# First modulation columns of a streaming encoder layer loaded by contraction rows, with the modulation dealt to three engines

## The chip, the cores and the metric

One core of one Trainium2 chip runs the whole program in one launch. The metric is device time in microseconds (us), the median of several runs. Before the change it is 1027.61 us (three runs, 1024.23 to 1028.01). The engines are TensorE (PE; its weight loads are PEld), VectorE (DVE), ScalarE (ACT), GpSimd (POOL) and SyncE (SP), which only issues transfers; a q behind a name (SPq, ACTq) is that engine's row of transfer issues. All data is 32-bit float.

## The reference, cut to what matters

One layer works on 256 prompt tokens and 64 sample tokens, 320 rows of width 1024. What the change touches is the head of the layer:

```python
mod = jax.nn.silu(c) @ p['w_cond'] + p['b_cond']            # w_cond: 1024 x 6144
shift_m, scale_m, gate_m, shift_f, scale_f, gate_f = jnp.split(mod, 6, axis=-1)
h = layer_norm(x) * (1 + scale_m[:, None]) + shift_m[:, None]
proj = h @ p['w_in']                                        # w_in: 1024 x 8208
(qa, ka, va, ga, lra, qb, kb, vb, gate_a, gate_b) = jnp.split(proj, IN_OFFSETS, axis=-1)
```

`c` has one row for the prompt and one for the sample. The first 2048 columns of `w_cond` give `shift_m` and `scale_m`, without which no projection can start. Then follow gated linear attention on qa, ka, va, stick-breaking attention on qb, kb, vb, a merge, and a mixture of 32 experts whose weights are most of the bytes.

## The kernel before, in words

**Products.** A matrix product is made of three: both operands are split into a rounded part (`hi`) and the rest (`lo`), and PE adds hi x hi, lo x hi and hi x lo over eight blocks of 128 contraction rows (`three`, lines 1143 to 1155; the three products are lines 1150 to 1152). One call of `feat` makes 128 output columns of `w_in` for all 320 tokens. Its group goes to one of three banks in turn (`PROJ_BANKS`); `free_bank` waits until ACT has taken the group three before it.

**Weights.** `w_in` comes in chunks of 512 columns (2 MB), which serve four groups. `projection_groups` lists groups and chunks (`DENSE`). Two places, ring0 and ring1, are used in turn; one chunk, the first half of va, has a place of its own, `extra`. SP issues the chunks in one order (line 436 on), sorted by when the place comes free, and waits for `consumed`: the last group that reads what lies there. So the chunks go qa to ring0, ka to ring1, va's first half to extra, va's second half to ring0 when qa is done, qb's first half to ring1 when ka is done, and from then on each into the place of the chunk before the last.

**Splitting the weights.** For projection n, ACT casts 128 columns to the `hi` part (`high(n)`, line 824), and POOL subtracts (`rest`, line 599) to get the `lo` part. ACT takes a finished group out of its bank (`take`) and then at once casts three projections ahead:

```python
act.wait_ge(*arrived(i))            # in high(n): the chunk that projection n reads
...
if n in PROJECTIONS:                # at the end of take()
    high(PROJECTIONS.index(n) + 3)
```

Groups of va are also turned by PE; each turn (`vat`) is one more group, PE makes it behind the next va group, and ACT takes it in `extras()`, behind the cast that `take` ends with. ACT's order for va is thus: take va1, cast the first part of va's second half, take vat0, take va2, and so on. The group va3 goes into the bank that vat0 leaves.

**The head.** The first 2048 columns of `w_cond` come as four chunks of 512 columns, all contraction rows, in the order 0, 2, 1, 3 (`COND_ORDER`), into ring0, ring1, ring2 (later the place of the `hi` part) and `cond_slot`. For each, `cond_rows` makes the two rows of products (32 products of 128 columns, line 1101), ACT copies them out, `cond_turn` turns them (line 1109) and ACT puts them into `mod`. After two chunks the first half of `h`, blocks 0 to 3, can be modulated; after four chunks the second half. DVE makes even blocks: scale and shift (line 1699, prompt and sample apart), the cast to hi (1702) and the rest (1704). ACT makes scale, shift and cast of odd blocks (799, 802), POOL their rest (609). PE then makes the low-rank group `lra`, block by block as they come, with dummy products between (`idle_products`, line 1091), and after four more of these the first projection, qa0.

Of the kernel before, what the change touches and what calls it, by code (L numbers as in the profile page):

```python
# [15 lines left out]
F32 = mybir.dt.float32  # L16
# [3 lines left out]
ALU = mybir.AluOpType  # L20
# [37 lines left out]
ROW_BANKS = (7, 2, 6)  # L58
COND_ORDER = (0, 2, 1, 3)

# [4 lines left out]
def projection_groups():  # L65
# [31 lines left out]
    for n, c in enumerate(COND_ORDER):  # L97
        cond(c, n)
        turned()
    groups.append(("lra", 0, "act", None))  # L100
# [41 lines left out]
def build(nc, a, out):  # L142
    ctx = ExitStack()
    with ctx:
# [93 lines left out]
        xn = on  # L238
        ck = wgt
        ke = pd[0]  # L240
        htmp = [pd[k % 2][:, k // 2, :] for k in range(KT)]
# [162 lines left out]
        def _(sp):  # L404
# [16 lines left out]
            def freed(i):  # L421

                before = [n for n in range(i) if DENSE[n][2] == DENSE[i][2]]
                if DENSE[i][2] == EXTRA_SLOT:
                    return freed(i - 1)
                if DENSE[i][2] in OUT_SLOTS:
                    return group_index("bb", KT - 1) + 1
                if DENSE[i][2] == COND_SLOT and len(before) == 1:
                    return group_index("ga", 0)
                return consumed(before[-1])[1] if before else 0  # L430

            def turn(i):

                return freed(i) - (1.5 if DENSE[i][0] == "cond" and DENSE[i][2] == COND_SLOT else 0)

            for i in sorted(range(ND), key=turn):
                name, c0, slot = DENSE[i]
                before = [n for n in range(i) if DENSE[n][2] == slot]
                if before:
# [82 lines left out]
        def _(pool):  # L522
# [69 lines left out]
            def rest(upto):  # L592
# [20 lines left out]
            pool.wait_ge(S["proj_ready"], group_index("va", 3) + 1)  # L613
            pool.memset(kb[:, :, T:T + 64], 0.0)
# [109 lines left out]
        def _(act):  # L724
# [14 lines left out]
            def take(name, i):  # L739
# [4 lines left out]
                act.wait_ge(S["proj_ready"], n + 1)  # L744
                if name == "cr":
                    ins = X.activation(crow[:, :], src[:, 0:P], ACT.Copy)
# [39 lines left out]

            def take_cond(order):
                for c in order:
                    take("cr", c)
                    take("ct", c)  # L790

            take_cond(COND_ORDER[0:2])
            act.wait_ge(S["lra_in"], 48)
            X.activation(w_lra_hi[:, :, :], w_lra[:, :, :], ACT.Copy).then_inc(S["lra_hi"], 1)

            def modulate(k):
# [8 lines left out]
            act.wait_ge(S["mod_ready"], 1)  # L805
            modulate(1)
            modulate(3)
            take_cond(COND_ORDER[2:4])
            act.wait_ge(S["mod_ready"], 2)
            modulate(5)  # L810
            modulate(7)
            act.dma_start(s0[:, :, :], a["state_gla"][0, 0].rearrange("h k v -> k h v")).then_inc(S["misc_in"], 16)
# [243 lines left out]
        def _(pe):  # L1056
# [35 lines left out]

            def cond_rows(idle=0):

                b = free_bank()
                for _ in range(idle):
                    mm(b[:, 0:P], ident[:, :], ident[:, :], start=True, stop=True)
                w = chunk()
# [18 lines left out]
            def value_turn(name, i):  # L1117
# [5 lines left out]
                close(last)  # L1123

            pe.wait_ge(S["silu_ready"], 1)
            cond_rows()
            cond_turn()
            pe.wait_ge(S["xn_ready"], 3)
# [9 lines left out]
            last.then_inc(S["xn_t"], 1)  # L1138
            for idle in (0, 6, 10):
                cond_rows(idle)  # L1140
                cond_turn()

            def three(b, c, hi, lo, x_hi, x_lo, first=False, ready=None):

                for k in range(KT):
                    if first:
                        pe.wait_ge(S["h_pool" if k % 2 else "h_dve"], k // 2 + 1)
                    if ready:
# [8 lines left out]
            def feat(x_hi, x_lo, ready=None):  # L1157

                n = PROJECTIONS.index(g[0])
                b = free_bank()  # L1160
                pe.wait_ge(S["lo_ready"], n + 1)
                close(three(b[:, 0:T], slice((n % 4) * P, (n % 4 + 1) * P), w_hi, w_lo_of[DENSE[GROUPS[g[0]][3]][2]], x_hi, x_lo,
                            ready=ready))
# [192 lines left out]
            def gate_turn():  # L1356

                pe.wait_ge(S["mod_ready"], 3)
                pe.wait_ge(S["kb_tok"], 6)
# [266 lines left out]
        def _(dve):  # L1626
# [33 lines left out]
            dve.wait_ge(S["silu_ready"], 1)  # L1660
            ch.add(V.tensor_copy(cols[:, :], bank[7][:, 0:72]))
            reciprocal(1, 0, 3)
            for t in range(3):
# [21 lines left out]

            for j in range(2):
                dve.wait_ge(S["taken_act"], taken_count(group_index("ct", 2 + j), "act"))
                ch.done()
                for first in (4 * j, KT + 4 * j):
                    ch.add(V.tensor_tensor(mod[:, first:first + 4, :], mod[:, first:first + 4, :],  # L1690
                                           cols[:, 16 + first:20 + first].unsqueeze(2).to_broadcast([P, 4, 2]), ALU.add))
                ch.done()
                first = KT + 4 * j
                V.tensor_scalar(mod[:, first:first + 4, :], mod[:, first:first + 4, :], 1.0, None, ALU.add)\
                    .then_inc(S["mod_ready"], 1)
                dve.wait_ge(S["mod_ready"], j + 1)
                for k in (4 * j, 4 * j + 2):
                    for g_, c in ((0, slice(0, SEQ)), (1, slice(SEQ, T))):
                        ch.add(V.tensor_scalar(htmp[k][:, c], htmp[k][:, c], mod[:, KT + k, g_:g_ + 1],
                                               mod[:, k, g_:g_ + 1], ALU.mult, ALU.add))  # L1700
                    ch.done()
                    ch.add(V.tensor_copy(h_hi[:, k, :], htmp[k]))
                    ch.done()
                    V.tensor_tensor(h_lo1[:, k, :], htmp[k], h_hi[:, k, :].bitcast(F32), ALU.subtract)\
                        .then_inc(S["h_dve"], 1)

            for t in range(3):
# [529 lines left out]
```

## Time and profile before

| what | value |
|---|---|
| runs | 1024.23, 1027.61, 1028.01 us; median 1027.61 us |
| span of the profiled execution | 1023.1 us |
| time of the profiled execution around its span | not given; the runs are 1.1 to 4.9 us above the span |
| PE busy | 930.6 us, 91% |
| DVE, ACT, POOL busy | 430.7, 274.6, 332.1 us |
| mean granted TensorE clock | 0.975 of full speed |
| moved by transfers | 295.67 MB, mean 289 GB/s |

How to read it: a busy share is an average over stages. Here the head (the first 48 us) waits for transfers and short steps, the projections from 48 us keep PE full with a few gaps, and from 550 us on the experts stream their weights at some 425 GB/s. An engine's idle time matters only where another waits for it.

### The profile page before, as it was taken

What the parts mean: (1) busy time and instruction counts of PE and PEld (TensorE: products, weight loads), DVE (VectorE), ACT (ScalarE), POOL (GpSimd) and SP (SyncE); (2) the same over time, 40 slices, a digit from 0 to 9 for tenths busy, and PEclk for the clock granted to TensorE, in tenths of its full rate; (3) what the DMA queues carried; (4) which work ended last, traced back from release to release, by engine and by line L of the source; (5) the groups of instructions that cost most, each with busy time, mean ns of one, the idle gap of its engine ahead of it and who ended that gap; (6) DMA issues with size and microseconds to landing.
All of it is one profiled execution on the core that took longest, in us unless ns stands there. A gap on an engine that the chain in (4) does not pass through costs nothing.

```text
span 1023.1 us, 14681 instructions
## 1 busy us (share of the span) xinstructions
PE 930.6 (91%) x5907; PEld 621.0 (61%) x5907; DVE 430.7 (42%) x879; ACT 274.6 (27%) x453; POOL 332.1 (32%) x277
## 2 busy tenths in 40 slices
PE   1899999999999999999998999999998898899885
PEld 1689998897798988998753343444433343343331
DVE  2401068845553335658873333332323322232327
ACT  1454343342475757634140000000000000000110
POOL 7465467773224434562001111111111111111204
PEclk9999999999999999999999999999999999999998
DMA  9962434366559575468498999999999999999993
GB/s 326 322 130 83 82 84 86 92 129 167 195 167 243 178 191 213 135 234 314 192 387 336 422 425 424 425 427 425 424 425 425 426 427 426 423 427 426 426 362 109
DMA packets 61550, 295.67 MB, mean 289 GB/s; under 512 B 7577, under 2 KB 9249, under 8 KB 48634
## 3 DMA queue, kind: packets, MB, share of 16 engines
q1 hardware_dynamic: 50568, 277.41, 73.6%
q10 hardware_dynamic: 4914, 9.28, 2.6%
q0 software_dynamic: 6016, 8.26, 2.4%
q8 instruction: 37, 0.61, 0.2%
q14 instruction: 15, 0.12, 0.0%
HBM read 291.55 MB, written 14.70 MB: 299 GB/s over the span
## 4 chain that ended last, share of the span: by engine, by line
PE 55%; DMA 28%; DVE 7%; ACT 4%; issue 3%; POOL 2%; SPq 0%; ACTq 0%; POOLq 0%
DMA ring<-in_w_exp_up 19%; PE bank L1516 14%; PE bank L1150 7%; PE bank L1152 7%; PE bank L1151 7%; PE bank L1539 6%; DMA ring<-in_w_in 5%; DMA ring<-in_w_cond 2%; DMA expert_inputs<-hf 1%; PE bank L1101 1%; DMA ring<-in_w_branch_a 1%; PE bank L1506 1%; DVE hf L2080 1%; PE bank L1528 1%; ACT hf L1011 1%
## 5 line engine op out<-in xcount | busy, mean ns | idle before, releaser
L599 POOL TENSOR_TENSOR w_lo<-ring,w_hi 128x1024 fp32r<-128x1024 f32 x76 | 184.4, 2441 | 158.9 <-ACT w_hi L824 158.9
L1516 PE MATMUL bank<-ring,hf 128*64 128x512 f32 x992 | 220.6, 597 | 16.6 <-DMA ring<-in_w_exp_up 16.6
L1150 PE MATMUL bank<-h_hi,w_hi 128*128 128x320 f32 x576 | 184.1, 320 | 6.3 <-POOL w_lo L599 5.1
L1152 PE MATMUL bank<-h_hi,w_lo 128*128 128x320 f32 x576 | 179.3, 311 | 0.0
L1516 PEld LDWEIGHTS bank<-ring,hf 128*64 128x64 f32 x992 | 75.6, 138 | 158.8 <-issue 148.2
L1011 ACT ACTIVATE hf<-bank 64x512 f32<-64x512 f32 x31 | 18.3, 589 | 428.7 <-PE bank L1516 428.7
L1539 PE MATMUL bank<-ring,he 128*64 128x512 f32 x512 | 128.8, 649 | 0.6 <-DVE he L2084 0.5
L1151 PE MATMUL bank<-h_lo,w_hi 128*128 128x320 f32 x384 | 119.8, 312 | 0.0
L1150 PEld LDWEIGHTS bank<-h_hi,w_hi 128*128 128x128 f32 x576 | 109.3, 190 | 12.8 <-issue 7.6
L655 POOL DMA_INDIRECT xrow<-expert_inputs,sidx x31 | 31.8, 1025 | 238.7 <-DVE sidx L2050 210.4
L1152 PEld LDWEIGHTS bank<-h_hi,w_lo 128*128 128x128 f32 x576 | 109.3, 190 | 0.0
L2080 DVE TENSOR_TENSOR hf<-hf,bank 64x512 f32<-64x512 f32 x31 | 21.4, 690 | 200.6 <-ACT hf L1011 200.6
L824 ACT ACTIVATE w_hi<-ring 128x1024 fp32r<-128x1024 f32 x76 | 79.7, 1051 | 36.4 <-DMA ring<-in_w_in 27.4
L1539 PEld LDWEIGHTS bank<-ring,he 128*64 128x64 f32 x512 | 37.6, 149 | 69.4 <-issue 65.9
L664 POOL DMA_INDIRECT expert_rows<-ystage,sidx x30 | 30.4, 1014 | 148.1 <-DVE ystage L2065 148.1
L1151 PEld LDWEIGHTS bank<-h_lo,w_hi 128*128 128x128 f32 x384 | 73.5, 191 | 0.0
L2065 DVE SCALAR_TENSOR_TENSOR ystage<-bank,share,hf 128x512 f32<-128x512 f32 x32 | 24.0, 751 | 83.9 <-issue 51.9
L1151 PE MATMUL bank<-oa_hi,w_hi 128*128 128x320 f32 x192 | 59.3, 309 | 0.0
L1739 DVE TENSOR_TENSOR pd<-pd,ka 128x640 f32<-128x640 f32 (+1 forms) x8 | 40.5, 5061 | 41.2 <-ACT pd L856 41.2
L1475 PEld LDWEIGHTS bank<-vcol,onehot 128*128 128x128 f32 (+1 forms) x192 | 26.1, 188 | 26.0 <-issue 23.5
L1528 PE MATMUL bank<-ident,hf 64*128 64x64 f32 x124 | 20.7, 287 | 19.1 <-DVE hf L2080 19.1
L1151 PEld LDWEIGHTS bank<-oa_hi,w_hi 128*128 128x128 f32 x192 | 36.1, 188 | 0.0
(409 smaller groups left out, 1300.5 us busy)
## 6 DMA issues: line engine op xcount, KB each, us to landing
ring<-in_w_exp_down SPq DMA_DIRECT2D x32, 2048.0 KB, 31.2
ring<-in_w_exp_gate SPq DMA_DIRECT2D x31, 2048.0 KB, 29.3
ring<-in_w_exp_up SPq DMA_DIRECT2D x31, 2048.0 KB, 32.8
ring<-in_w_in SPq DMA_DIRECT2D x15, 2048.0 KB, 13.9
cond_slot<-in_w_cond SPq DMA_DIRECT2D x9, 2048.0 KB, 8.4
ring<-in_w_cond SPq DMA_DIRECT2D x3, 2048.0 KB, 20.0
ring<-in_w_branch_b SPq DMA_DIRECT2D x2, 2048.0 KB, 10.5
ring<-in_w_branch_a SPq DMA_DIRECT2D x2, 2048.0 KB, 10.3
```

Of the source, the lines that this page charges most:

```text
L599: pool.tensor_tensor(w_lo_of[slot][:, :, c], raw[:, :, c], w_hi[:, :, c].bitcast(F32), ALU.subtract)\
L655: pool.indirect_dma_start(out=xrow[b][:, :], out_offset=None, in_=hbuf[:, :], in_offset=bass.IndirectOffsetOnAxis(ap=sidx[r][:, 1:2], axis=0),
L664: pool.indirect_dma_start(out=ybuf[:, :], out_offset=bass.IndirectOffsetOnAxis(ap=sidx[r][:, 0:1], axis=0), in_=ystage[b][:, :], in_offset ...
L824: X.activation(w_hi[:, :, c], raw[:, :, c], ACT.Copy).then_inc(S["hi_ready"], 1)
L1150: mm(b, hi[:, k, c], x_hi[:, k, :], start=(k == 0), stop=False)
L1151: mm(b, hi[:, k, c], x_lo[:, k, :], start=False, stop=False)
L1152: last = mm(b, lo[:, k, c], x_hi[:, k, :], start=False, stop=(k == KT - 1))
L1516: last = mm(bank[1][64 * q:64 * q + 64, :], xg[:, k % 4, k // 4, :], ring[s + q][:, k * FF:k * FF + FF], start=(k == 0), stop=(k == KT - 1 ...
L1528: last = nc.tensor.transpose(bank[6][:, f * SLOTS:(f + 1) * SLOTS], quarters[:, f, :], ident[0:SLOTS, 0:SLOTS])
L1539: last = mm(bank[3][64 * c:64 * c + 64, :], he[:, f, :], ring[s + 2][:, f * D + c * CB:f * D + c * CB + CB], start=(f == 0), stop=(f == FT ...
L1739: V.tensor_tensor(dl, dl, halves(ka, n)[0], ALU.mult)
L2080: V.tensor_tensor(gs[0:SLOTS, :], gs[SLOTS:P, :], bank[1][SLOTS:P, :], ALU.mult).then_inc(S["hrow_ready"], 1)
```

## The change

The first 2048 condition columns are loaded by contraction rows: blocks 0 and 1 into ring0, 2 and 3 into ring1, 4 and 5 into ring2 (2 MB each), block 6 into `cond_slot` and block 7 into ring6 (1 MB each). A row of such a transfer is 2048 columns instead of 512. All products add up in one bank (32 products of 512 columns), ACT copies it once (`first_crow`), PE turns it with four transposes into one bank, ACT moves `mod` in one step, and one DVE addition adds the bias (1 is added to the scale's bias beforehand). There is one modulation of all eight blocks instead of two of four: DVE scales blocks 0, 2, 4, 6, 7 and makes the rest of 0, 2, 4; ACT scales 1, 3, 5; POOL makes the rest of 1, 3, 6, 5, 7. DVE also makes the `lo` part of the first projection's weights. The place `extra` now holds qa, which SP loads right behind the condition blocks without a wait; ka goes to ring0 and va's first half to ring1.

```diff
-COND_ORDER = (0, 2, 1, 3)
+FIRST_CONDS = ((0, (0, 1)), (1, (2, 3)), (2, (4, 5)), (COND_SLOT, (6,)), (6, (7,)))
+ACT_K, DVE_K = (1, 3, 5), (0, 2, 4, 6, 7)
+POOL_K = (1, 3, 6, 5, 7)
...
-            chunk(matrix, first + i * P, EXTRA_SLOT if (name, i) == ("va", 0) else None)
+            chunk(matrix, first + i * P, EXTRA_SLOT if (name, i) == ("qa", 0) else None)
...
+    for slot, ks in FIRST_CONDS:
+        chunk("first_cond", ks, slot)
+    groups.append(("cr", 0, "act", len(chunks) - 1))
+    groups.append(("ct", 0, "act", None))
...
+            if i < len(FIRST_CONDS):
+                return S["proj_ready"], 1
...
-                if DENSE[i][2] == EXTRA_SLOT:
-                    return freed(i - 1)
+                if i <= len(FIRST_CONDS):
+                    return 0
...
-            rests = [0]
+            rests = [1]
...
-            for k in range(1, KT, 2):
-                pool.wait_ge(S["h_act"], k // 2 + 1)
+            for k in POOL_K:
+                pool.wait_ge(*((S["h_act"], ACT_K.index(k) + 1) if k in ACT_K else (S["h_dve"], DVE_MADE.index(("hi", k)) + 1)))
...
+            def first_cond(i):
...
+                for r, k in enumerate(ks):
+                    for m in range(4):
+                        last = mm(bank[0][32 * m:32 * m + 32, :], silu_c[:, k, :], w[:, r, m * CB:m * CB + CB], start=(k == 0),
+                                  stop=(k == KT - 1), skip_group_check=True)
...
-            for idle in (0, 6, 10):
-                cond_rows(idle)
-                cond_turn()
+            pe.wait_ge(S["const_ready"], 2)
+            for i, idle in ((2, 7), (3, 2), (4, 0)):
+                last = first_cond(i)
+                idle_products(bank[2], idle)
+            close(last)
+            pe.wait_ge(S["taken_act"], 1)
+            b = free_bank()
+            for j in range(4):
+                last = nc.tensor.transpose(b[:, j * P:j * P + P], first_crow[:, j * P:j * P + P], ident[:, :])
+            close(last)
...
+            for k in DVE_K:
+                for g_, c in ((0, slice(0, SEQ)), (1, slice(SEQ, T))):
+                    ch.add(V.tensor_scalar(htmp[k][:, c], htmp[k][:, c], mod[:, KT + k, g_:g_ + 1],
+                                           mod[:, k, g_:g_ + 1], ALU.mult, ALU.add))
                 ch.done()
...
+                V.tensor_copy(h_hi[:, k, :], htmp[k]).then_inc(S["h_dve"], 1)
+                if k not in POOL_K:
+                    dve.wait_ge(S["h_dve"], DVE_MADE.index(("hi", k)) + 1)
                     V.tensor_tensor(h_lo1[:, k, :], htmp[k], h_hi[:, k, :].bitcast(F32), ALU.subtract)\
                         .then_inc(S["h_dve"], 1)
...
+            V.tensor_tensor(w_lo_of[EXTRA_SLOT][:, :, 0:P], raw[:, :, 0:P], w_hi[:, :, 0:P].bitcast(F32), ALU.subtract)\
+                .then_inc(S["h_dve"], 1)
```

**SP, the first transfers.** Before (the last of `w_cond`, then of `w_in`: qa, ka, va's two halves, qb's first half):

```order
L453 DMA ring2<-in_w_cond 128x8x512
L453 DMA ring0<-in_w_in 128x8x512 [waits proj_ready]
L453 DMA ring1<-in_w_in 128x8x512 [waits proj_ready]
L453 DMA extra<-in_w_in 128x8x512
L453 DMA ring0<-in_w_in 128x8x512 [waits proj_ready]
L453 DMA ring1<-in_w_in 128x8x512 [waits proj_ready]
```

Now (the two short ones of `w_cond`, then the same five chunks of `w_in`):

```order
L448 DMA cond_slot<-in_w_cond 128x2048
L448 DMA ring6<-in_w_cond 128x2048
L465 DMA extra<-in_w_in 128x8x512
L465 DMA ring0<-in_w_in 128x8x512 [waits proj_ready]
L465 DMA ring1<-in_w_in 128x8x512 [waits proj_ready]
L465 DMA ring0<-in_w_in 128x8x512 [waits proj_ready]
L465 DMA ring1<-in_w_in 128x8x512 [waits proj_ready]
```

The chunk in `extra` moved from third to first. The fourth, va's second half, goes to ring0 in both, but ring0 held qa before and holds ka now, so it waits for ka's last group instead of qa's; qb's first half waits for va3 instead of ka's last group.

**ACT, in the middle of va.** In the changed program (sp0 and ab0 are where va0, va2 and va1, va3 go; in the program before the rows read the same but for their line numbers and `extra` with its chunk_in9 in the first):

```order
L833 ACTIVATE w_hi<-ring1 128x8x128 [waits proj_ready,chunk_in1]
L778 ACTIVATE ab0<-bank0 128x320 [waits proj_ready]
L833 ACTIVATE w_hi<-ring0 128x8x128 [waits proj_ready,chunk_in0]
L781 ACTIVATE va<-bank1 128x2x128 [waits proj_ready]
L782 ACTIVATE va<-bank1 64x128
L778 ACTIVATE sp0<-bank2 128x320 [waits proj_ready]
```

The third row is the first that waits for va's second half (chunk_in0), and the two behind it empty bank1, which va3 needs. Their order did not move; what moved is the load that the third row waits for.

**DVE, the modulation.** Now, from the one addition to `mod` (pd are the eight blocks; the group of four rows for block 0 comes twice more, for 2 and 4):

```order
L1715 TENSOR_TENSOR mod<-mod,cols 128x32 [waits dve_chain,taken_act,xt_ready]
L1720 TENSOR_SCALAR pd<-pd,mod 128x256 [waits mod_ready]
L1720 TENSOR_SCALAR pd<-pd,mod 128x64
L1723 CAST h_hi<-pd 128x320 [waits dve_chain]
L1726 TENSOR_TENSOR h_lo<-pd,h_hi 128x320 [waits h_dve]
```

Before, two such groups of four stood behind each of two additions; now three stand behind one, then two groups without the last row, for blocks 6 and 7, and the subtraction of the first weights.

## Rows read from the trace of the kernel before

**Rows 1.** Page, chain of waits that ended last, shares by engine.

```profile
PE 55%; DMA 28%; DVE 7%; ACT 4%; issue 3%; POOL 2%; SPq 0%; ACTq 0%; POOLq 0%
```

**Rows 2.** Timeline of PE in the head: start, length, line, operation, idle before.

```profile
21.76 3.64 PE L1101 MATMUL bank<-ring,silu_c 128*32 128x128 f32 x64 [13.49 <-DMA ring<-in_w_cond]
...
32.47 1.95 PE L1101 MATMUL bank<-ring,silu_c 128*32 128x128 f32 x64
...
46.44 1.04 PE L1091 MATMUL bank<-mask_sb,ident_b 128*128 128x512 bf16 x4
47.65 0.38 PE L1150 MATMUL bank<-h_hi,w_hi 128*128 128x320 f32 x1 [0.17 <-POOL w_lo L599]
```

**Rows 3.** Chain of waits in order of time, 28 to 48 us: start, length, what.

```profile
40.87 0.18 DVE mod L1694
...
43.91 1.00 POOL h_lo L609
...
44.95 2.56 POOL w_lo L599
```

**Rows 4.** Transfer issues at 12.39, 61.99 and 79.76 us: KB, us to landing.

```profile
ring<-in_w_cond SPq DMA_DIRECT2D x1, 2048.0 KB, 20.0
...
ring<-in_w_in SPq DMA_DIRECT2D x1, 2048.0 KB, 14.9
...
ring<-in_w_in SPq DMA_DIRECT2D x1, 2048.0 KB, 11.7
```

**Rows 5.** Timeline of SP's issues, the last of w_cond and two of w_in.

```profile
12.39 5.31 SPq L453 DMA_DIRECT2D ring<-in_w_cond  x1
...
61.99 0.37 SPq L453 DMA_DIRECT2D ring<-in_w_in  x1
...
79.76 0.37 SPq L453 DMA_DIRECT2D ring<-in_w_in  x1
```

**Rows 6.** Windows: stretch, its length, five engines' busy us, PEclk, DMA share, GB/s.

```profile
20.00:32.00 12.00, 9.46 (x164) 8.53 (x165) 3.95 (x13) 1.11 (x5) 4.09 (x23) 1.00 1.05 387
205.00:214.00 9.00, 6.74 (x40) 6.58 (x39) 8.90 (x4) 1.38 (x2) 6.57 (x5) 0.81 1.01 171
600.00:700.00 100.00, 94.76 (x456) 40.51 (x454) 34.29 (x97) 4.71 (x8) 15.28 (x15) 0.97 1.01 425
```

**Rows 7.** Timeline of DVE, blocks 4 and 6 of the modulation.

```profile
41.08 0.64 DVE L1699 TENSOR_SCALAR pd<-pd,mod 128x256 f32<-128x256 f32 x2
41.75 0.33 DVE L1702 CAST h_hi<-pd 128x320 fp32r<-128x320 f32 x1
42.11 0.49 DVE L1704 TENSOR_TENSOR h_lo<-pd,h_hi 128x320 fp32r<-128x320 f32 x1
...
44.23 1.03 DVE L1704 TENSOR_TENSOR h_lo<-pd,h_hi 128x320 fp32r<-128x320 f32 x1
```

**Rows 8.** Timeline of ACT, single rows between 63 and 130 us.

```profile
63.28 0.59 ACT L837 ACTIVATE la<-bank 128x512 f32<-128x512 f32 x1
...
87.14 1.05 ACT L824 ACTIVATE w_hi<-ring 128x1024 fp32r<-128x1024 f32 x1
88.08 0.38 ACT L764 ACTIVATE va<-bank 128x256 f32<-128x256 f32 x1
88.35 0.26 ACT L765 ACTIVATE va<-bank 64x128 f32<-64x128 f32 x1
...
107.37 1.05 ACT L824 ACTIVATE w_hi<-ring 128x1024 fp32r<-128x1024 f32 x1
...
129.79 1.06 ACT L824 ACTIVATE w_hi<-ring 128x1024 fp32r<-128x1024 f32 x1 [6.52 <-DMA ring<-in_w_in]
```

**Rows 9.** Timeline of PE: va3's first product, the turn behind it, a stall.

```profile
90.70 0.39 PE L1150 MATMUL bank<-h_hi,w_hi 128*128 128x320 f32 x1
...
94.30 0.49 PE L1122 MATMUL bank<-ident,sp 128*128 128x128 f32 x3
...
209.35 0.38 PE L1150 MATMUL bank<-h_hi,w_hi 128*128 128x320 f32 x1 [2.26 <-POOL w_lo L599]
```

More of the change, by code:

```diff
@@ L58 @@
 ROW_BANKS = (7, 2, 6)
-COND_ORDER = (0, 2, 1, 3)
+FIRST_CONDS = ((0, (0, 1)), (1, (2, 3)), (2, (4, 5)), (COND_SLOT, (6,)), (6, (7,)))
+ACT_K, DVE_K = (1, 3, 5), (0, 2, 4, 6, 7)
+POOL_K = (1, 3, 6, 5, 7)
+DVE_MADE = [(part, k) for k in DVE_K for part in ("hi", "lo") if part == "hi" or k not in POOL_K] + [("w_lo", 0)]
 EXTRA = ("cr", "ct", "vat", "vbt")
@@ L239, in build @@
         ck = wgt
+        first_crow = wgt[0]
         ke = pd[0]
@@ L432, in turn @@
             def turn(i):
-                return freed(i) - (1.5 if DENSE[i][0] == "cond" and DENSE[i][2] == COND_SLOT else 0)
+                return freed(i) - (1.5 if DENSE[i][0] == "cond" else 0)
             for i in sorted(range(ND), key=turn):
                 name, c0, slot = DENSE[i]
+                if name == "first_cond":
+                    dst = (cond_slot if slot == COND_SLOT else ring[slot])[:, 0:len(c0) * 4 * CB].rearrange("p (k n) -> p k n", n=4 * CB)
+                    src = a["w_cond"][0].rearrange("(k p) n -> p k n", p=P)[:, c0[0]:c0[-1] + 1, 0:4 * CB]
+                    sp.dma_start(dst, src).then_inc(arrived(i)[0], 16)
+                    continue
                 before = [n for n in range(i) if DENSE[n][2] == slot]
@@ L744, in take @@
                 act.wait_ge(S["proj_ready"], n + 1)
-                if name == "cr":
+                if (name, i) == ("cr", 0):
+                    ins = X.activation(first_crow[:, :], src[:, :], ACT.Copy)
+                elif (name, i) == ("ct", 0):
+                    ins = X.activation(mod[:, 0:2 * KT, :].rearrange("p (m j) g -> p m j g", j=4),
+                                       src[:, :].rearrange("p (j m c) -> p m j c", j=4, m=4)[:, :, :, 0:2], ACT.Copy)
+                elif name == "cr":
                     ins = X.activation(crow[:, :], src[:, 0:P], ACT.Copy)
@@ L785, in _ @@
             deviation(0, 3)
[L787 to L792, printed above, removed]
             act.wait_ge(S["lra_in"], 48)
             X.activation(w_lra_hi[:, :, :], w_lra[:, :, :], ACT.Copy).then_inc(S["lra_hi"], 1)
+            take("cr", 0)
+            take("ct", 0)
             def modulate(k):
@@ L805, in _ @@
             act.wait_ge(S["mod_ready"], 1)
[L806 to L811, printed above, removed]
+            for k in ACT_K:
+                modulate(k)
             act.dma_start(s0[:, :, :], a["state_gla"][0, 0].rearrange("h k v -> k h v")).then_inc(S["misc_in"], 16)
@@ L1091, in idle_products, with cond_rows @@
                     mm(b[:, :], ident_b[:, :], mask_sb[:, :], start=True, stop=True)
-            def cond_rows(idle=0):
+            def cond_rows():
                 b = free_bank()
-                for _ in range(idle):
-                    mm(b[:, 0:P], ident[:, :], ident[:, :], start=True, stop=True)
                 w = chunk()
@@ L1123, in value_turn @@
                 close(last)
+            def first_cond(i):
+                slot, ks = FIRST_CONDS[i]
+                pe.wait_ge(*arrived(i))
+                w = (cond_slot if slot == COND_SLOT else ring[slot])[:, 0:len(ks) * 4 * CB].rearrange("p (k n) -> p k n", n=4 * CB)
+                for r, k in enumerate(ks):
+                    for m in range(4):
+                        last = mm(bank[0][32 * m:32 * m + 32, :], silu_c[:, k, :], w[:, r, m * CB:m * CB + CB], start=(k == 0),
+                                  stop=(k == KT - 1), skip_group_check=True)
+                return last
             pe.wait_ge(S["silu_ready"], 1)
-            cond_rows()
-            cond_turn()
+            first_cond(0)
+            first_cond(1)
             pe.wait_ge(S["xn_ready"], 3)
@@ L1661, in _ @@
             ch.add(V.tensor_copy(cols[:, :], bank[7][:, 0:72]))
+            ch.done()
+            ch.add(V.tensor_scalar(cols[:, 24:32], cols[:, 24:32], 1.0, None, ALU.add))
             reciprocal(1, 0, 3)
@@ L1684, in _ @@
             dve.wait_ge(S["xt_ready"], 10)
-            for j in range(2):
-                dve.wait_ge(S["taken_act"], taken_count(group_index("ct", 2 + j), "act"))
-                ch.done()
[L1689 to L1703, printed above, removed]
+            dve.wait_ge(S["taken_act"], taken_count(group_index("ct", 0), "act"))
@@ new lines, in _ @@
+            ch.done()
+            V.tensor_tensor(mod[:, 0:2 * KT, :], mod[:, 0:2 * KT, :],
+                            cols[:, 16:16 + 2 * KT].unsqueeze(2).to_broadcast([P, 2 * KT, 2]), ALU.add).then_inc(S["mod_ready"], 1)
+            dve.wait_ge(S["mod_ready"], 1)
+            for k in DVE_K:
+                for g_, c in ((0, slice(0, SEQ)), (1, slice(SEQ, T))):
+                    ch.add(V.tensor_scalar(htmp[k][:, c], htmp[k][:, c], mod[:, KT + k, g_:g_ + 1],
+                                           mod[:, k, g_:g_ + 1], ALU.mult, ALU.add))
+                ch.done()
+                V.tensor_copy(h_hi[:, k, :], htmp[k]).then_inc(S["h_dve"], 1)
+                if k not in POOL_K:
+                    dve.wait_ge(S["h_dve"], DVE_MADE.index(("hi", k)) + 1)
```

14 lines of the change are left out of this document (6 added, 8 removed).

## The prediction

> **What bounds the kernel now.** I read the chain of waits first. PE holds 55% of it and transfers 28% [rows 1]: no engine bounds the whole, so the change is worth what it moves in its own stage and in the stages that this stage feeds. The timeline of PE shows the head. The last condition chunk is issued at 12.39 us and lands 20.0 us later, at 32.4 [rows 4, 5]; PE begins on it at 32.47 [rows 2], so until there the head waits for transfers. From there to the first projection, qa0, at 47.65 [rows 2] are 15.2 us of short steps: the modulation's second half is ready on DVE at 41.05 (40.87 + 0.18), POOL's last rest of h ends at 44.9, the rest of the first weights at 47.5 [rows 3]. Behind qa0 PE works without a gap worth a row until well behind va. There I looked for what the change moves beside the head: the places of the weight chunks. The chunk for va's second half is issued at 61.99, lands after 14.9 us and lies ready for ten us before ACT casts from it at 87.14; qb's first half is issued when ka is done, at 79.76, and takes 11.7 us [rows 4, 5, 8].
>
> **The head, part by part.**
> *Transfers.* The eight MB (8.39 million bytes) are the same, in rows of 8 KB instead of 2 KB. The 2 KB rows ran at 387 GB/s; expert weights in 16 KB rows run at 425 [rows 6]. At 387 the eight MB take 21.7 us, at 425 19.7. 8 KB lies nearer to the long rows; I take a landing at 30.6, with 30.4 and 32.4 as ends. Two 1 MB loads instead of one add an issue that waits behind others anyway.
>
> A rule of the Trainium skill speaks against this gain (DMA: Bandwidth & Descriptors, section Specifications): transfers of 512 B and more already run at line rate, so rows of 2 KB would gain nothing from being longer. The trace differs: 387 against 425 GB/s. By the rule the head ends 1.8 us later than I take it; that is the third rival.
>
> *Products.* PE makes the same number of columns. One block (4 products of 512 columns) is half of what a chunk's 32 products of 128 columns take, 1.95 us [rows 2], so 0.98; only the last block stands behind the last landing, the others and the nine dummy products (about 0.26 each, four in 1.04 [rows 2]) lie in the waits between landings, some 4.9 us for 2 MB. Were that cover gone, nine dummies would cost 2.3 us.
>
> *Turn and bias.* What stood twice on the path after the last data now stands once: a copy of 128x512 out of a bank (0.59, as the same size [rows 8]), four transposes (about 0.8), ACT's small copy (about 0.2), one addition on DVE (0.18 [rows 3]) and hand-overs, 2.0 in all with 0.25 for these. `mod` is ready at 30.6 + 1.0 + 2.0 = 33.6, against 41.05.
>
> *Modulation.* This takes most of it back: eight blocks stand behind that point, before it was four, with four already made. One block on DVE is 0.64 + 0.33 + 0.49 = 1.46 [rows 7]. DVE and POOL do not run freely beside each other: the same subtraction took 1.03 in place of 0.49 where POOL's rest of h (43.91 to 44.91) was running, and ended 0.35 behind that [rows 3, 7]. So I add them up from POOL's first rest on, at 1.5: five rests on POOL at about 0.9 (1.00 with some waiting [rows 3]) are 4.5; DVE's four pairs of scaling are 2.6, two rests 1.0, the first weights' rest at most 0.49 x 1024/320 = 1.6, less what is fixed in it, 1.2; the casts I put beside POOL. 1.5 + 9.3 gives the last piece at 33.6 + 10.8 = 44.4. ACT's three blocks and its first casts end sooner and cost nothing. The ends: with no blocking DVE alone needs 8; with every gap kept, 11.5. PE's last three products and four dummies are 1.5 more [rows 2]: qa0 starts at **45.9**, a gain of **1.7 us**. POOL's 2.56 us for the first weights [rows 3] are off the path, as DVE makes them. The ends are 42.9 (a gain of 4.7) and, with the late landing and PE's clock at its lower level of 1.2 GHz after sparse work (3.64 instead of 1.95 for the same products at the start [rows 2], so up to 1.7 us), 50.1, a loss of 2.4.
>
> **What the moved place costs.** `extra` now serves qa, which needs no head start: 2 MB at 387 GB/s land some 5.4 us behind the condition blocks, at 36, when ACT is still scaling. Two others lose theirs. va's second half now waits for ka's last group instead of qa's: it is issued at 79.76 minus the gain instead of 61.99 [rows 5]. With 14.9 us it lands at 94.66, 7.5 us behind the 87.14 at which ACT wants it (both less the gain). ACT waits in order, and behind that cast stand the two copies that empty vat0's bank, into which va3 goes. They end 1.5 us after the cast begins (88.35 + 0.26 - 87.14 [rows 8]). So va3 starts 14.9 + 1.5 + 0.1 = 16.5 us after ka's end; it used to start 90.70 - 79.76 = 10.94 after it [rows 5, 9]. PE stands still for **5.55 us**, before it did not wait at all. That ACT sits in such waits is seen later, 6.52 us for a chunk [rows 8]; there no group was short of a bank, as no turned groups stand between.
>
> The gap costs more than its length. After 2.26 us without work at 209.35 [rows 9], PEclk is 0.81 over the nine us from 205 to 214 [rows 6]: between the levels 1.2 and 2.4 GHz that is 3.4 us at the lower one, up to 1.7 us lost. After 5.5 us idle I put **1.4**; the ends are 0 and 1.7.
>
> qb's first half now waits for va3, whose products end at 94.30, and ACT reached its cast at 107.37 [rows 8, 9], 13.1 us later; 11.7 us of loading [rows 4] fit with 1.4 to spare. From there each chunk follows the last but one as before, every transfer waits for groups, and the shift goes through to the end: no later stage starts by itself.
>
> **Sum.** -1.7 + 5.55 + 1.4 = **+5.25 us**. The profiled execution's span of 1023.1 becomes 1028.4; what lies around the span is not given, the median stands 4.5 above it, and I add to the median: 1027.6 + 5.3 = **1032.9 us**, slower by 0.5%, about what a measurement of this kernel can tell from no change. With both ends of the head and the clock the forecast's own span is 1028.5 (5.55 - 4.7) to 1037 (5.55 + 1.4 + 2.4).
>
> **The rivals.**
> 1. *The load is quicker where it now stands.* va's second half moves 2 MB in 14.9 us, qb's first in 11.7 [rows 4], for no reason that the code shows. At 11.7 the stall is 2.35 and the clock may hold: -1.7 + 2.35 = +0.7, 1028.3 us. For it: loads differ. Against it: 14.9 was measured with no other load in the queue, and the same bytes go to the same place.
>
> The Trainium skill (SBUF — State Buffer, section SBUF: two separate sides) says that transfers and compute engines cannot slow each other. Then the rate would not depend on which products run beside it, which lowers this rival's chance; no row here shows it by itself.
>
> 2. *Faster: the weights are in time.* If va's second half takes under 10.94 - 1.6 = 9.3 us, va3 waits for nothing and the head's gain stands whole: -1.7, or -4.7 at its end, and -5.3 if DVE and POOL do not block each other at all and the clock stays up; 1022.3 to 1025.9 us. Only the condition loads have been that fast; no load of `w_in` in the rows is.
> 3. *The rows bring nothing.* The condition blocks land at 32.4: +5.25 + 1.8 = +7.1, 1034.7 us.
> 4. *The delay is swallowed.* A later stage waits for something that does not depend on va: 0, 1027.6 us. I found no such transfer.
>
> **How the numbers follow.** Forecast 0.62, of which its ends put 0.36 past +0.5% (5.1 us) and 0.26 within; rival 1 0.12, within; rival 2 0.06, 0.04 past -0.5%; rival 3 0.15, 0.14 slower; rival 4 0.05, within. Faster 0.04, same 0.46, slower 0.50. The range, 1027.0 to 1037.5, leaves out rival 2 and the far end of the forecast.
>
> **What would show it.** Of the changed kernel: the last condition block landing near 30.6; `mod` near 33.6; DVE's scalings stretched beside POOL's rests; qa0 near 46. Then the transfer of va's second half issued at ka's end near 78, ACT idle 7 us or more before that cast with the load as releaser, PE idle some 5.5 us before va3 with ACT as releaser, and the granted clock down behind it. I am wrong if va3 starts without a gap, if the load takes under 10 us, or if qa0 starts before 43 or after 49.

## The result, and the profile after

The changed kernel took **1029.03 us** (median of 12 runs, 1026.34 to 1032.40), the kernel before on the same chip 1025.90 (12 runs, 1022.97 to 1029.20): ratio 1.0035, 95% interval 1.0021 to 1.0049. By the ratio that is 3.6 us more (3.1 by the medians), inside the half per cent that a measurement of this kernel can tell from no change, though its interval lies above 1. The profiled execution took 1028.89 us with a span of 1027.1, 4.0 above the span of before.

The timeline of PE, changed kernel: start, length, line, operation, idle before.

```profile
30.13 1.06 PE L1139 MATMUL bank<-ring,silu_c 128*32 128x512 f32 x8
31.92 0.66 PE L1165 MATMUL bank<-ident,wgt 128*128 128x128 f32 x4 [0.72 <-ACT wgt L758]
...
44.67 0.50 PE L1175 MATMUL bank<-h_hi,w_hi 128*128 128x320 f32 x1
...
87.60 0.49 PE L1129 MATMUL bank<-ident,ab 128*128 128x128 f32 x3
92.22 0.63 PE L1175 MATMUL bank<-h_hi,w_hi 128*128 128x320 f32 x1 [4.13 <-ACT va L782]
...
98.22 0.49 PE L1129 MATMUL bank<-ident,sp 128*128 128x128 f32 x3
98.55 0.60 PE L1211 MATMUL bank<-tri_tau,la 128*128 128x256 f32 x2
```

Read it against [rows 2, 9]. The head is won: qa0 starts at 44.67 instead of 47.65. Then PE, which used to go from a turn straight into va3, stands still for 4.13 us, with ACT's last copy of a `va` tile as releaser. va3 then takes 6.00 us (92.22 to 98.22) where it took 3.60 (90.70 to 94.30). The stage behind it, of which `tri_tau` is the first product, began at 94.63 and begins at 98.55. In the kernel before, the turn ahead of va3 and that product stand in these rows:

```profile
90.45 0.49 PE L1122 MATMUL bank<-ident,ab 128*128 128x128 f32 x3
...
94.63 0.60 PE L1186 MATMUL bank<-tri_tau,la 128*128 128x256 f32 x2
```

Why ACT is late stands in its own timeline, and why the load is late in SP's issue and the row on its transfer (KB, us from issue to landing):

```profile
90.68 1.06 ACT L833 ACTIVATE w_hi<-ring 128x1024 fp32r<-128x1024 f32 x1 [6.30 <-DMA ring<-in_w_in]
91.64 0.37 ACT L781 ACTIVATE va<-bank 128x256 f32<-128x256 f32 x1
91.91 0.26 ACT L782 ACTIVATE va<-bank 64x128 f32<-64x128 f32 x1
```

```profile
76.90 0.37 SPq L465 DMA_DIRECT2D ring<-in_w_in  x1
...
ring<-in_w_in SPq DMA_DIRECT2D x1, 2048.0 KB, 13.8
```

va's second half is issued at ka's end, lands 13.8 us later at 90.7, and ACT waits 6.30 us for it with vat0's two copies queued behind the cast. In the kernel before the same load was issued at 61.99 [rows 5]. The clock is in the windows (stretch, its length, busy us of PE, PEld, DVE, ACT, POOL, PEclk, DMA share, GB/s): over va3 PEclk is 0.56, so most of it ran at 1.2 of 2.4 GHz. The first row is the head, for [rows 6].

```profile
12.00:29.00 17.00, 13.36 (x82) 4.76 (x87) 6.59 (x20) 0.56 (x2) 10.56 (x50) 1.00 1.02 407
...
92.20:98.20 6.00, 5.98 (x24) 5.99 (x25) 0.00 (x0) 1.66 (x4) 4.31 (x2) 0.56 0.00 0
```

And the modulation, timelines of DVE and POOL, to be read beside [rows 7]:

```profile
32.90 0.19 DVE L1715 TENSOR_TENSOR mod<-mod,cols 128x32 f32<-128x32 f32 x1 [6.20 <-issue]
33.12 0.64 DVE L1720 TENSOR_SCALAR pd<-pd,mod 128x256 f32<-128x256 f32 x2
...
34.56 1.19 DVE L1720 TENSOR_SCALAR pd<-pd,mod 128x256 f32<-128x256 f32 x2
...
41.55 1.21 DVE L1730 TENSOR_TENSOR w_lo<-extra,w_hi 128x1024 fp32r<-128x1024 f32 x1
```

```profile
39.66 1.78 POOL L621 TENSOR_TENSOR h_lo<-pd,h_hi 128x320 fp32r<-128x320 f32 x2 [2.78 <-DVE h_hi L1723]
41.71 1.77 POOL L621 TENSOR_TENSOR h_lo<-pd,h_hi 128x320 fp32r<-128x320 f32 x1 [0.27 <-DVE h_hi L1723]
```

`mod` is ready at 33.09 instead of 41.05, 7.96 us earlier. Of these, 3.2 us are the landing of the last block or chunk (29.2 instead of 32.4) and 4.8 the shorter way from there to `mod` (3.85 us instead of 8.65). Half of the 4.8 had been idle products: in the kernel before, PE made them ahead of the last chunk, which had long been there (issued at 2.52, landed 13.7 us later).

```profile
35.33 2.40 PE L1097 MATMUL bank<-ident 128*128 128x128 f32 x20
37.66 1.95 PE L1101 MATMUL bank<-cond_slot,silu_c 128*32 128x128 f32 x64
```

But from the ready `mod` to qa0 it now takes 11.58 us instead of 6.60: 2.98 of the 7.96 are left. A row's two scalings take 1.19 beside POOL's work and 0.64 alone; POOL's single rest of 0.9 takes 1.77 beside DVE's.

From qa0 on, the kernel before needs 46.98 us to the first `tri_tau` product, the changed one 53.88. This distance is free of the head and is used below, as is the distance from the ready `mod` to qa0.

### The profile page after: what moved, and what is told of

It is laid out like the page before. It is cut to its first block, busy times and chain, and to the rows that moved or that the text cites. A ratio compares the mean times of both kernels' runs of the same rounds, so it can differ in the third digit from the quotient of the medians.

```text
span 1027.1 us, 14233 instructions
## 1 busy us (share of the span) xinstructions
PE 933.7 (91%) x5679; PEld 615.9 (60%) x5692; DVE 428.7 (42%) x878; ACT 272.8 (27%) x444; POOL 331.1 (32%) x277
## 4 chain that ended last, share of the span: by engine, by line
PE 55%; DMA 29%; DVE 7%; issue 3%; ACT 3%; POOL 2%; SPq 0%; ACTq 0%; POOLq 0%
DMA ring<-in_w_exp_up 18%; PE bank L1541 14%; PE bank L1175 7%; PE bank L1177 7%; PE bank L1176 7%; PE bank L1564 6%; DMA ring<-in_w_in 4%; DMA cond_slot<-in_w_cond 2%; DMA ring<-in_w_cond 2%; DMA expert_inputs<-hf 1%; DMA ring<-in_w_branch_a 1%; PE bank L1108 1%; PE bank L1531 1%; DVE hf L2106 1%; PE bank L1553 1%
## 5 line engine op out<-in xcount | busy, mean ns | idle before, releaser
L1564 PE MATMUL bank<-ring,he 128*64 128x512 f32 x512 | 131.9, 662 | 0.7 <-DVE he L2110 0.5
L676 POOL DMA_INDIRECT expert_rows<-ystage,sidx x30 | 30.4, 1013 | 148.1 <-DVE ystage L2091 148.1
## 6 DMA issues: line engine op xcount, KB each, us to landing
ring<-in_w_in SPq DMA_DIRECT2D x15, 2048.0 KB, 13.8
```

Of the source, the lines that this page charges most:

```text
L676: pool.indirect_dma_start(out=ybuf[:, :], out_offset=bass.IndirectOffsetOnAxis(ap=sidx[r][:, 0:1], axis=0), in_=ystage[b][:, :], in_offset ...
L1564: last = mm(bank[3][64 * c:64 * c + 64, :], he[:, f, :], ring[s + 2][:, f * D + c * CB:f * D + c * CB + CB], start=(f == 0), stop=(f == FT ...
```

## The experiments

Theory W: the loss is the wait for va's second half, passed on by ACT's order, and the clock behind it. The first three runs test its three links, the fifth the move of places without the rest. Theories D, C, I, K and P are about the head. Where nothing else is said, the edit is of the changed kernel.

**va's second half in `extra`.**

```diff
-chunk(matrix, ..., EXTRA_SLOT if (name, i) == ("qa", 0) else None)
+chunk(matrix, ..., EXTRA_SLOT if (name, i) in (("qa", 0), ("va", 4)) else None)
...
```

By the lines left out, the other chunks keep their alternation, and the padding of `kb`, which lies in the same place, is zeroed behind va7 instead of qa3.

> Edit: the changed kernel with the second half of va's weights sent to `extra` once qa has left it, instead of into the place that ka frees. Theory W (the changed kernel's loss is the wait of va's second half, 4.4 us, and 2.4 us of va3 at the lower clock behind it; the head has gained 3.0 us): that load is issued at qa's end near 60 us and lands by 75, there is no gap before va3, va3 starts near 87.9 and the first tri_tau product near 91.8 instead of 98.55; 6.8 us less than the changed kernel, 3.0 us less than the kernel before (ratio to before 0.997). Rival 1 (the wait only moves to a later load, qb's first half): a gap of over 2 us before qb0 and at most 3 us less than the changed kernel. Rival 2 (the clock falls there without the gap as well): 4.4 us less than the changed kernel, 0.5 us less than before.

1020.56 us against 1024.17 of before: ratio 0.9964 [0.9951, 0.9977]. PE's timeline and the transfer:

```profile
87.96 0.49 PE L1130 MATMUL bank<-ident,ab 128*128 128x128 f32 x3
91.81 0.49 PE L1130 MATMUL bank<-ident,sp 128*128 128x128 f32 x3
92.13 0.60 PE L1212 MATMUL bank<-tri_tau,la 128*128 128x256 f32 x2
```

```profile
59.49 0.37 SPq L465 DMA_DIRECT2D extra<-in_w_in  x1
...
extra<-in_w_in SPq DMA_DIRECT2D x1, 2048.0 KB, 13.8
```

The load takes as long as in the changed kernel (13.8 us) but is issued 17.4 us earlier. From qa0 (45.03) to `tri_tau` are 47.10 us, as in the kernel before. No gap opened before qb's first half; two that the changed kernel does not have, 1.2 and 0.8 us of PE waiting for GpSimd's rests, came only at 194.8 and 216.1. Theory W holds, both rivals fall: one entry in the table of places turns a loss of 3.6 us into a gain of 3.6, each against the kernel before on its own chip.

**ACT's order alone.** Loads and places stay; only the cast that waits goes behind vat0's copies.

```diff
-take("va", i); extras()
+take("va", i, i != 1); extras()
+if i == 1: high(PROJECTIONS.index(group_index("va", 4)))
```

> Edit: the changed kernel with vat0's two copies ahead of the cast that waits for va's second half, on ScalarE; loads and places as in the changed kernel. Theory W, with the order on ScalarE as what passes the late load on to TensorE: va3 starts near 87.9 although the load still lands near 90.7; vat1's turn behind it waits up to 1 us for va2's copy, which stands behind the cast; 5.5 to 6.8 us less than the changed kernel, 2 to 3 us less than before. Rival (TensorE needs the weights themselves, so the order of the copies only moves the wait from va3 to va4): a gap of about 4 us before va4 and the time of the changed kernel within 1 us.

ACT's and PE's timelines:

```profile
87.42 0.38 ACT L781 ACTIVATE va<-bank 128x256 f32<-128x256 f32 x1
87.69 0.26 ACT L782 ACTIVATE va<-bank 64x128 f32<-64x128 f32 x1
93.82 1.06 ACT L833 ACTIVATE w_hi<-ring 128x1024 fp32r<-128x1024 f32 x1 [5.87 <-DMA ring<-in_w_in]
```

```profile
90.74 0.49 PE L1131 MATMUL bank<-ident,ab 128*128 128x128 f32 x3
...
95.35 0.52 PE L1131 MATMUL bank<-ident,sp 128*128 128x128 f32 x3 [0.60 <-ACT sp L778]
95.70 0.60 PE L1213 MATMUL bank<-tri_tau,la 128*128 128x256 f32 x2
```

ACT still waits 5.87 us for the load, and PE has gone from 4.13 idle to 0.60, where it was expected, with va3 at the upper clock: 47.88 us from qa0 to `tri_tau`, 6.0 less than the changed kernel. So what held PE was a bank, not the weights. The time is a partial miss: 1023.98 us, ratio 0.9997 [0.9986, 1.0008], where 2 to 3 us less than before was expected. In the profiled execution the head was 3.15 us later than in the changed kernel's (qa0 at 47.82); the section on the hardware comes back to that. The other eleven executions (1022.07 to 1026.35) have no profile, so whether a late head made the miss in them too is open.

**The gap filled.**

```diff
+if i == 3: idle_products(bank[6], 18)
 feat(h_hi, h_lo1)
```

> Edit: the changed kernel with 18 idle products (128x512, about 0.22 us each) put into the gap before va3; the wait stays. Theory W: the clock stays at its upper level behind the gap, va3 takes 3.6 us instead of 6.0, its start stays near 92.2; 2.4 us less than the changed kernel, 1.5 us more than before. Rival (the fall of the clock has another cause than the idle gap, or comes back later): va3 takes 6.0 us, or another 6.8 us at the lower clock shows up within the next 20 us; the time of the changed kernel within 1 us.

1026.51 us, ratio 1.0024 [1.0012, 1.0036]: 2.3 us more than before instead of 3.6. Windows over the filled gap and over va3:

```profile
89.30:93.60 4.30, 4.13 (x20) 1.79 (x19) 0.00 (x0) 1.48 (x4) 0.35 (x1) 1.00 0.48 95
93.65:97.20 3.55, 3.55 (x24) 3.55 (x25) 0.00 (x0) 1.65 (x4) 3.55 (x2) 1.00 0.02 5
```

```profile
93.65 0.42 PE L1175 MATMUL bank<-h_hi,w_hi 128*128 128x320 f32 x1 [0.17 <-ACT va L782]
...
97.27 0.49 PE L1129 MATMUL bank<-ident,sp 128*128 128x128 f32 x3
97.60 0.60 PE L1213 MATMUL bank<-tri_tau,la 128*128 128x256 f32 x2
```

PEclk stays at 1.00 and va3 takes 3.62 us (93.65 to 97.27); qa0 to `tri_tau` are 51.41, 2.47 less than the changed kernel, and the wait is still there. Against the changed kernel's first profile the clock's share is 2.4 to 2.5 us, and it comes from PE's idle time. The time shows less of it: 1.5 us more than before was expected, 2.3 came, and the interval overlaps that of the changed kernel (1.0017 to 1.0047 in the last experiment).

**The old dealing.** New loads and places, but ACT scales 1, 3, 5, 7, DVE 0, 2, 4, 6 with their rests, POOL takes the odd rests and the first weights' rest.

```diff
-ACT_K, DVE_K = (1, 3, 5), (0, 2, 4, 6, 7)
-POOL_K = (1, 3, 6, 5, 7)
+ACT_K, DVE_K = (1, 3, 5, 7), (0, 2, 4, 6)
+POOL_K = (1, 3, 5, 7)
...
```

> Edit: the changed kernel with the old dealing: ScalarE scales rows 1, 3, 5, 7, VectorE 0, 2, 4, 6 with their rests, GpSimd takes the rests of ScalarE's rows and w_lo of qa's first piece. Theory D (the new dealing chains VectorE and GpSimd, whose operations stretch each other: GpSimd sits idle 2.78 us for VectorE's row 6, and both end late): row 7's rest near 39.7, GpSimd's w_lo from 39.7 to 42.2, qa0 near 42.3 to 43 instead of 44.67; 1.7 to 2.4 us less than the changed kernel. Rival (the dealing is what brought the head's gain, because ScalarE's four rows and its casts end later than three engines do): qa0 at 45 or later; 0.3 to 2 us more than the changed kernel.

Theory D fell, and by far: 1035.08 us, ratio 1.0110 [1.0094, 1.0126], some 7 us more than the changed kernel. From `mod` to qa0 17.85 us. DVE and POOL:

```profile
39.68 4.72 DVE L1720 TENSOR_SCALAR pd<-pd,mod 128x256 f32<-128x256 f32 x2
44.43 2.40 DVE L1723 CAST h_hi<-pd 128x320 fp32r<-128x320 f32 x1
46.86 0.49 DVE L1726 TENSOR_TENSOR h_lo<-pd,h_hi 128x320 fp32r<-128x320 f32 x1
```

```profile
39.58 7.06 POOL L611 TENSOR_TENSOR w_lo<-extra,w_hi 128x1024 fp32r<-128x1024 f32 x3 [0.17 <-ACT w_hi L833]
```

I had added up each engine's own durations. POOL's three weight rests, 2.35 us each, hold DVE's next three operations for one each: 0.64 became 4.72, 0.33 became 2.40. The Trainium skill (SBUF — State Buffer, section SBUF: two separate sides) has the rule: GpSimd and those VectorE instructions that run in a two-port mode or read two inputs from SBUF share a port pair as an exclusive lock, and the one that comes second waits for the whole instruction. The trace agrees: 4.72 us are two of POOL's rests, 2.40 is one; in which mode VectorE's scalings and casts ran, no row shows. So the new loads without the new dealing lose time in the head: qa0 comes at 50.81, in the kernel before at 47.65.

**The places alone, in the kernel before.** qa in `extra`, va's first half in the ring; condition chunks and dealing as before.

> Edit: the kernel before with the move of places alone (qa's weights in `extra`, va's first half in a ring place, so its second half waits for ka's end); condition chunks and modulation as before. Theory W: qa0 stays near 47.65, because what it waits for is the modulation; va's second half is issued at ka's end near 79.9 and lands near 93.7; va3 starts near 95.2 instead of 90.70 and takes 6.0 us; 6.9 us more than before (ratio 1.0067), with 4.5 of them as the wait and 2.4 as the clock. Rival (the wait needs the earlier head of the changed kernel): va3 within 1 us of 90.70, the time within 1 us of before.

1033.18 us, ratio 1.0077 [1.0055, 1.0099], where 1.0067 was expected. PE, and the load with its issue:

```profile
96.14 0.64 PE L1150 MATMUL bank<-h_hi,w_hi 128*128 128x320 f32 x1 [6.63 <-ACT va L765]
```

```profile
78.33 0.37 SPq L453 DMA_DIRECT2D ring<-in_w_in  x1
...
ring<-in_w_in SPq DMA_DIRECT2D x1, 2048.0 KB, 16.3
```

The wait needs nothing else of the change. It was longer here, because the load took 16.3 us. In the six other executions that issue it at ka's end it took 13.7 to 14.0; why 16.3 here stays open. This execution was the slowest of the six, 1039.52 us, but 6.4 of its us were lost behind `tri_tau`, not here.

**POOL's order**, 5 before 6, to fill its 2.78 us of idle time.

> Edit: the changed kernel with GpSimd's rests in the order 1, 3, 5, 6, 7 instead of 1, 3, 6, 5, 7. Theory I (GpSimd's 2.78 us of idle time before row 6 lies on the head's path, since row 5 is ready 2.4 us earlier): the last rest ends near 42.6 instead of 43.48, from modulation ready to qa0 10.7 us instead of 11.58; 0.5 to 0.9 us less than the changed kernel. Rival C (GpSimd's operation beside VectorE's row 4 stretches that row by as much as is won): 11.4 us or more, no difference that the runs can show.

`mod` to qa0 took 11.57 us (before this edit 11.58), the time 1030.01, ratio 1.0037 [1.0021, 1.0053]. Rival C holds: what POOL fills, DVE pays.

**No POOL between `mod` and the first weights' rest**, with va's second half in `extra`. ACT scales four rows, DVE the other four; DVE makes all eight rests, in the order of their rows.

```diff
+DVE_MADE = [("hi", 0), ("lo", 0), ("hi", 2), ("lo", 1), ("lo", 2), ("hi", 4), ("lo", 3), ("lo", 4), ("hi", 6), ("lo", 5),
+            ("lo", 6), ("lo", 7), ("w_lo", 0)]
-for k in POOL_K: ...
+pool.wait_ge(S["h_dve"], len(DVE_MADE))
...
```

> Edit: the kernel with va's second half in `extra`, and the dealing changed so that GpSimd does nothing from the ready modulation to w_lo of qa's first piece: ScalarE scales rows 1, 3, 5, 7, VectorE 0, 2, 4, 6, and VectorE takes all eight rests and that w_lo. Theory C (VectorE is held up while GpSimd works, 1.19 against 0.64 us for a row's scaling beside GpSimd's rest and 4.72 us beside its w_lo, so the work given to GpSimd is paid for on VectorE): by undisturbed durations 4 x 1.44 + 4 x 0.45 + 1.03 = 8.6 us of VectorE behind the ready modulation, qa0 8.8 to 9.4 us behind it instead of 11.58; 2.2 to 2.8 us less than the kernel with va in `extra` alone, about 6 us less than before. Rival (VectorE alone is more work than three engines share): 11.6 us or more, no gain against that kernel.

1019.71 us, ratio 0.9939 [0.9915, 0.9963]: 5.9 us less than before, and by the ratios some 2.5 less than with va in `extra` alone, where the two intervals still overlap a little. DVE ends the last weights' rest 8.24 us behind `mod` (8.6 by the sum), but qa0 comes 10.21 behind it, not 8.8 to 9.4: PE's products on rows and the idle products between them stood back to back and were the next bound.

**Idle products in front of the condition blocks**, 18 and 6, in the kernel with va in `extra`.

> Edit: the kernel with va's second half in `extra`, with 18 idle products (128x128) on TensorE before the first condition block and 6 before the second. Theory K (the head's spread, modulation ready at 33.1 to 36.2 us in the profiles, comes from when TensorE's clock rises, 17.5 to 26.6 us: at the lower level the first two blocks take 3.2 to 3.6 us each instead of 1.9 and the transposes 2.7 instead of 2.0): the clock is up before 17 us, the first blocks take 1.9 us, modulation ready at 32.5 to 33.5; 0 to 2.5 us less than the kernel without idle products, and runs closer together. Rival (the landings of the blocks spread, and set the head): the clock rises earlier, and modulation is ready at the same times as without.

The first blocks take 1.92 us instead of up to 3.64, but `mod` is ready at 33.73, where the same kernel without them had 33.45: in this execution the rival holds, the last landing (30.6) sets it. 1023.16 us, ratio 0.9980 [0.9964, 0.9996], no better than without. It does not clear the theory away for every execution: in the second experiment's profile the second of these blocks took 3.64 us, PE did not wait for a load behind it, and it came to the last block 1.9 us after its landing. PEclk reads 1.00 over the head in both profiles, so that only the durations speak for the clock.

**The rows' idle products taken out**, in the kernel without POOL.

```diff
-if first and k:
-    idle_products(bank[6], 1)
```

> Edit: the kernel without GpSimd in the dealing (va's second half in `extra`), with the seven idle products between the rows of the first low-rank product taken out. Theory P (behind the quicker rests TensorE itself is the bound: at the lower clock a row's three products and its idle product take 1.25 us and stand back to back from 39 us to qa0): qa0 8.5 to 9.2 us behind the ready modulation instead of 10.2; 0.5 to 1.5 us less than with them. Rival (without them the clock falls further into qa, and what is won at its start is lost in its first pieces): qa0 earlier, but the first tri_tau product no earlier than 57.3 us behind the ready modulation, as with them; no difference.

1017.98 us, ratio 0.9931 [0.9912, 0.9949], 6.4 us less than before; by time this kernel and the one with the products (0.9939) can't be told apart, the traces tell them apart. DVE, and PE's first projection:

```profile
32.82 0.19 DVE L1711 TENSOR_TENSOR mod<-mod,cols 128x32 f32<-128x32 f32 x1 [6.29 <-issue]
...
34.49 0.63 DVE L1717 TENSOR_SCALAR pd<-pd,mod 128x256 f32<-128x256 f32 x2
...
40.03 1.22 DVE L1727 TENSOR_TENSOR w_lo<-extra,w_hi 128x1024 fp32r<-128x1024 f32 x1
```

```profile
41.40 0.39 PE L1173 MATMUL bank<-h_hi,w_hi 128*128 128x320 f32 x1
```

No scaling is stretched (0.63, where the changed kernel has 1.19), `mod` to qa0 takes 8.39 us, and qa's pieces are at the upper clock: `tri_tau` comes 55.38 us behind `mod`, with the idle products 57.30.

**Fewer idle products behind the blocks**, (7, 2) to (3, 0), on top of that.

> Edit: as in the kernel without row idle products, and the idle products behind the third condition block cut from 7 to 3, those behind the fourth from 2 to 0. Theory P2 (the idle products stand ahead of the last two blocks, which landed 0.8 to 0.9 us before TensorE took them): modulation ready 2.9 us behind the landing of the last block instead of 3.8; 0.5 to 0.9 us less than without this cut. Rival (the clock stays at the lower level through the last blocks and the modulation): no gain, or up to 1 us more.

From the last landing (issue 4.54 + 26.2 us) to `mod` 3.0 us, with the products 3.9 (4.65 + 24.5 to 33.01): that is the length expected, but it does not show the cut at work. With all the idle products in place this way took 3.1 us in the first experiment's profile and 3.2 in the one with idle products in front, where the last block also landed late (30.4 and 30.6; here 30.7). `mod` to qa0 grew from 8.39 to 8.95, so 0.3 is left of 0.9, and the time, 1018.55 us, ratio 0.9931 [0.9909, 0.9952], does not tell the two apart.

**The changed kernel once more.**

> The changed kernel itself, unedited, beside the two others on one chip: from modulation ready to qa0 11.6 us, a gap of 4 us before va3 and va3 at the lower clock, as in its first profile; 3 to 4 us more than before, 8 to 11 us more than the kernel without row idle products.

1028.16 us, ratio 1.0032 [1.0017, 1.0047]; 11.60 us from `mod` to qa0, 4.25 us idle before va3, va3 in 4.89. The kernel without row idle products is 10.2 us quicker than this one on the same chip: the same condition loads and the same move of qa, with va's second half in `extra` and without GpSimd or idle products between the rows.

## Why the prediction came out right

The time lay 3.9 us below the forecast and within its range. Of the 3.9, 1.7 are the base: I had added to 1027.6, the median of three runs, and twelve give 1025.9. The rest is the change itself, 3.1 to 3.6 us instead of 5.25: the sign, the place and the three terms were right, their sizes not. By the traces, at the first `tri_tau` product:

- **Head: -1.7 forecast, -2.98 measured.** The last block landed at 29.2 (4.64 + 24.6) instead of 30.6. PE took it 0.9 later: it had not waited for a load since 19.12, with a block that took 3.54 us instead of 1.92 and with idle products that I had put wholly into the waits. `mod` at 33.09 instead of 33.6; the pieces from there 11.58 us instead of 12.3. That most of the early `mod` is given back by eight rows in a chain, with DVE and POOL blocking each other, was right; a chain without blocking, my lower end with 8 us of DVE, was reached only with POOL left out (8.24). The size is that of these two profiles of the changed kernel (qa0 at 44.67 in both); in other executions the same landing came up to 2 us later.
- **Wait: 5.55 forecast, 4.37 measured** (92.22 less 87.85, which is the turn's start and the 0.25 us that lay between the two before). The load took 13.8 us instead of the 14.9 of [rows 4], and ACT waited 6.30 us, not 7 or more; the 1.5 from cast to free bank held (90.68 to 92.17).
- **Clock: 1.4 forecast, 2.40 measured** (6.00 less 3.60). This is the mis-sized step: I took the 3.4 us at the lower level that a gap of 2.26 us had cost [rows 6, 9]. Behind this gap it lasted through most of va3, PEclk 0.56 over six us, and cost more than the end of 1.7 that I gave it. The same kernel's second profile has 1.29 (4.89 less 3.60), within.
- Together -2.98 + 4.37 + 2.40 = 3.79, and 0.13 of small slack between qa0 and va3: 3.92 (98.55 less 94.63). The span is 4.0 longer. That the sum came this near is in part luck: the errors of the three terms, -1.28, -1.18 and +1.00, partly cancel. The shift went through, as I had put it, though not untouched: between 180 and 220 us PEclk is 0.91 in before and in the first profile of the changed kernel, 1.00 in its second.

**The rivals.** The quicker load (1) would have needed 11.7 us; every load of va's second half took 13.7 or more. The weights in time (2) is what the place in `extra` gives: 3.6 us less than before, within the 1.7 to 5.3 that this rival had (the far end, 5.3, stands there without its working). That long rows bring nothing (3), as the Trainium skill's rule on 512 B and more has it (DMA: Bandwidth & Descriptors, Specifications), did not happen: 407 GB/s in the head against 387 with 2 KB rows [rows 6], about half of the way to the 425 of the long rows. At these rates the eight MB differ by 1.1 us; what else brought the landing 3.2 us forward was not taken apart. No later stage swallowed the shift (4).

## What to carry to other kernels

When a buffer changes hands, list for each place when it comes free, before and after: giving the spare place to the load that is issued first took it from the load that needed the head start. An engine that works in order passes a late load on to whatever stands behind it, so ask what the queue behind the wait holds; two copies put ahead of one cast took 3.5 us of idle time off another engine. Work dealt out to VectorE and GpSimd was hardly shared here: count it as one chain, and try leaving GpSimd out until the other is done.

## What the runs showed of the hardware

- VectorE and GpSimd take turns instruction by instruction: three GpSimd operations of 2.35 us cost three VectorE operations one each (4.72 for two, 2.40 for the third), so short operations suffer by the length of the other engine's, not by its share. Without GpSimd, 8.2 us of VectorE work replaced a chain of 10.4 (33.09 to 43.48) on the two.
- The same last condition block, 1 MB behind 7 others, landed between 29.1 and 31.4 us in different executions (24.6 us behind an issue at 4.54; 26.5 behind one at 4.90), and `mod` followed 3.0 to 4.9 us behind. This is 2.1 of the 3.15 us by which the second experiment's head is late; the other 1.0 is PE, which took the block 1.9 us behind its landing instead of 0.9. The runs do not say what decides the landing.
- Twice the profiled execution of a quicker kernel lost most or all of its lead between 500 and 590 us, where the expert weights start: PEclk over that stretch is 0.89 with fewer idle products behind the blocks and 0.91 with idle products in front of them, but 0.98 with the rows' idle products out. In both the lower clock lies between 509 and 525 us, and the first lost some 5 us there against the third on the same instructions.

```profile
500.00:590.00 90.00, 84.74 (x427) 43.92 (x427) 41.33 (x145) 16.73 (x37) 11.00 (x14) 0.89 0.93 364
```

```profile
500.00:590.00 90.00, 82.97 (x454) 40.85 (x454) 42.93 (x152) 16.62 (x37) 12.36 (x15) 0.98 0.97 389
```

The first row is that of the kernel with fewer idle products, the second that without the rows' idle products. What starts the lower clock there was not tried. Behind the first `tri_tau` product the profiled executions took 926.6 to 935.0 us (928.5 in the kernel before, 928.5 and 929.6 in the changed kernel), so a single execution's time says little about a change of 3 us, and the distances within the first 100 us say more.
